# First third of x chunk 0 and the whole of x chunk 1 loaded through ScalarE's DMA queue

## The diff under test

Two loads move from SyncE's queue to ScalarE's: columns 0 to 351 of x chunk 0, and the whole of chunk 1. ScalarE issues them ahead of its first cast. The other loads keep their order on SyncE, and all semaphores and counts stay.

```diff
             load_piece(0, 0)
-            for c in range(3):
+            for c in range(1, 3):
                 rows = slice(c * TC, (c + 1) * TC)
                 sp.dma_start(x_raw[0][:, rows], x_chunks[0][:, rows]).then_inc(x_first_loaded[c], 16)
             load_piece(1, 0)
-            load_x(1)
             load_piece(0, 1)
             load_piece(1, 1)
             for k in range(2, 5):
...
+            act.dma_start(x_raw[0][:, 0:TC], x_chunks[0][:, 0:TC]).then_inc(x_first_loaded[0], 16)
+            act.dma_start(x_raw[1][:, :], x_chunks[1]).then_inc(x_loaded[1], 16)
             piece_high(0, 0)
             x_high(0)
             piece_high(1, 0)
```

## The computation

```python
def project_inputs(x, positions, w_in, b_forget):
    ...
    fq, fk, fv, ff, dq, dk, dv, iq, ik, iw = jnp.split(x @ w_in, points, axis=-1)
...
for l in range(DEPTH):
    fq, fk, fv, flf, dq, dk, dv, iq, ik, iw = project_inputs(yp, pos_p, w_in[l], b_forget[l])
    fox_o = fox_prompt(fq, fk, fv, flf)
    dsa_o = dsa_prompt(dq, iq, iw, dk, dv, ik, topk_prompt)
    mix = jnp.concatenate([fox_o, dsa_o], axis=-1) @ w_out[l]
    yp = post_sublayers(yp, mix, ...)
```

## Baseline

| what | before |
|---|---|
| time, median of 2 runs | 398.72 us (397.68 to 399.77) |
| profiled execution, its own time | 398.47 us |
| its span on the slowest core | 396.2 us (all cores 393.9 to 396.2) |
| PE busy | 378.2 us (96%) |
| ACT busy | 111.3 us (28%) |
| DVE busy | 192.7 us (49%) |
| DMA queue q1 (SyncE) | 69.70 MB |
| DMA queue q10 | 0.07 MB |

### Its profile

One profiled execution on the slowest core, in us unless ns is written; L12 is line 12 of the kernel. 1 busy time (PEld: TensorE's weight loads), 2 busy tenths in 40 slices (PEclk: granted clock), 3 DMA queues, 4 the chain that ended last, 5 costly groups with the idle time before them and its releaser, 6 DMA issues.

```text
span 395.1 us, 7300 instructions; the slowest of 8 cores (393.9 to 396.2 us)
## 1 busy us (share of the span) xinstructions
PE 378.2 (96%) x2971; PEld 343.9 (87%) x2971; DVE 192.7 (49%) x628; ACT 111.3 (28%) x207; POOL 33.6 (9%) x30
## 2 busy tenths in 40 slices
PE   7899999999999999998989999999999999999993
PEld 6799786699999999986656668999999999999992
DVE  2650400399999999996466566254100000001116
ACT  3632023474232132326334464114100000200003
POOL 0000021089421100000000000000000000000000
PEclk9999999999999999999899999999999999999999
DMA  7999041300961245179505740599999998881001
GB/s 167 323 270 280 17 152 49 113 3 3 312 220 56 62 122 166 56 209 307 204 7 169 259 160 2 183 302 315 356 342 318 308 357 286 261 280 52 2 1 55
DMA packets 20704, 70.22 MB, mean 178 GB/s; under 512 B 3352, under 2 KB 4504, under 8 KB 20416
## 3 DMA queue, kind: packets, MB, share of 16 engines
q1 hardware_dynamic: 20640, 69.70, 55.6%
q10 hardware_dynamic: 32, 0.07, 0.1%
HBM read 63.39 MB, written 6.37 MB: 177 GB/s over the span
## 4 chain that ended last, share of the span: by engine, by line
PE 90%; DVE 3%; DMA 2%; ACT 2%; issue 1%; SPq 1%; DVEq 0%
PE pp L1149 34%; PE pp L839 11%; PE pp L841 10%; PE pp L840 10%; PE pp L858 5%; PE pp L993 4%; PE pp L1039 4%; PE pp L1075 3%; DMA x_raw<-in_xT 2%; PE pp L916 1%; PE pp L885 1%; PE pp L1165 1%; ACT probs L700 1%; DVE probs L1447 1%; PE pp L869 1%
## 5 line engine op out<-in xcount | busy, mean ns | idle before, releaser
L839 PE MATMUL pp<-x_hi,w_hi 128*128 128x352 f32 (+1 forms) x264 | 88.0, 333 | 3.4 <-DVE x_lo L1262 1.8
L841 PE MATMUL pp<-x_hi,w_lo 128*128 128x352 f32 (+1 forms) x264 | 84.8, 321 | 0.0
L840 PE MATMUL pp<-x_lo,w_hi 128*128 128x352 f32 (+1 forms) x264 | 84.7, 321 | 0.0
L839 PEld LDWEIGHTS pp<-x_hi,w_hi 128*128 128x128 f32 (+1 forms) x264 | 48.4, 183 | 11.2 <-issue 7.9
L1149 PE MATMUL pp<-hT,w 128*128 128x132 f32 x512 | 58.1, 276 | 0.0
L1149 PEld LDWEIGHTS pp<-hT,w 128*128 128x128 f32 x512 | 57.8, 190 | 0.0
L840 PEld LDWEIGHTS pp<-x_lo,w_hi 128*128 128x128 f32 (+1 forms) x264 | 48.6, 184 | 0.5
L841 PEld LDWEIGHTS pp<-x_hi,w_lo 128*128 128x128 f32 (+1 forms) x264 | 48.4, 183 | 0.5
L1339 DVE TENSOR_SCALAR_CACHE_REDUCE rank<-score,cand 128x1024 f32<-128x1024 f32 x33 | 42.1, 1275 | 0.0
L1622 DVE TENSOR_TENSOR acts<-silu,pp 128x132 f32<-128x132 f32 x19 | 5.6, 293 | 61.6 <-PE pp L1149 61.6
L1149 PE MATMUL pp<-acts,w 128*128 128x132 f32 x308 | 35.0, 276 | 0.0
(11 more groups left out here) (236 smaller groups left out, 499.9 us busy)
## 6 DMA issues: line engine op xcount, KB each, us to landing
w<-in_w_late SPq DMA_DIRECT2D x43, 512.0 KB, 10.8
w_raw<-in_w_in SPq DMA_DIRECT2D x17, 512.0 KB, 6.2
w<-in_w_down SPq DMA_DIRECT2D x14, 512.0 KB, 4.9
w_raw<-in_w_late SPq DMA_DIRECT2D x9, 512.0 KB, 9.7
x_raw<-in_xT SPq DMA_DIRECT2D x7, 528.0 KB, 10.6
w<-in_w_down SPq DMA_DIRECT2D x7, 384.0 KB, 4.0
out_fkT<-fox_kT SPq DMA_DIRECT2D x4, 528.0 KB, 10.1
out_fvT<-vT SPq DMA_DIRECT2D x4, 528.0 KB, 3.8
```

The lines of the kernel that those rows point to most:

```text
L839: nc.tensor.matmul(out, hi[:, k, 0:cols], x_hi[:, k, rows], start=k == 0, stop=False)
L840: nc.tensor.matmul(out, hi[:, k, 0:cols], x_lo[:, k, rows], start=False, stop=False)
L841: mm = nc.tensor.matmul(out, lo[:, k, 0:cols], x_hi[:, k, rows], start=False, stop=k == KD - 1)
```

## On the chip

About level: a run takes 0.46% more time than it did.

The change made the kernel slower by just under half a per cent: 400.53 us (median) against 398.77 us in the runs beside it, ratio 1.0046, 95% interval 1.0033 to 1.0059. Some runs of both kernels took 423 to 441 us, at a lower granted clock on some of the cores; the ratio and its interval leave them out. The profiled execution took 399.57 us, with spans of 395.7 to 397.5 us on the eight cores (before: 393.9 to 396.2).

The account below looks back on a forecast made before the run. Start-up was taken as bound by chunk 2's data arriving, then nearly all by TensorE; 398.7 us minus about 0.5 for chunk 2's earlier products gave 398.2 us, 8 times in 10 between 396.6 and 400.0.

Parts of the forecast that it names:

- The sum: Whole kernel: 398.7 us minus about 0.5 for an earlier start of chunk 2's products gives 398.2 us.
- What the path goes through, before: Start-up: chunk 2's DMA (9.05 us), ScalarE's cast at 13.79, VectorE's subtraction from 14.90, TensorE at 16.31, then nearly all TensorE.
- The issues: Two 0.43 us issues leave SyncE ahead of chunk 2, two go on ScalarE before its first cast; neither on the path.
- Chunk 2 lands 0.3 to 1 us earlier: Early x loads: two queues may fill part of the low early DMA throughput, landing chunk 2 0.3 to 1 us earlier.
- The slow ramp: Early DMA: 69, 225, 79, 196, 192 GB/s in 1.125 us slices, against 339 to 372 later; two queues may fill part.
- Chunk 1 comes no later: Early x loads: chunk 1, on its own queue, overlaps chunk 0's second and third parts and comes no later than before.
- The parts of chunk 0 come a microsecond or two later, and do not set the start of chunk 2's products: Second and third parts: up to a microsecond or two later, not setting 16.31, since TensorE still waits 0.59 us for chunk 2.
- The clock: Start-up: chunk 1's rows crowd out chunk 0's thirds and first weights; TensorE starts late, idles, clocks lower: about 401 us.

## Looking back

### Why the prediction was wrong

It forecast 398.2 us, between 396.6 and 400.0; the time was 400.53 us, slower by 0.46%. The sum took 0.5 us off for an earlier start of chunk 2's products, and that start came 2.06 us later.

The main cause: chunk 1 (528 KB), on a queue of its own, was served beside the second and third parts of chunk 0 (176 KB each) and held them up. On the core looked at, core 4, the third part was cast at 8.99 us instead of 7.13. TensorE goes through its instructions in the order of the program, so it idled, its granted clock fell to 0.50 (1.2 GHz), and the 16 filler instructions that the program has between the third part and the next products took 3.62 us instead of 1.95. The products of chunk 2 then began at 18.70 us instead of 16.64 (medians of eight cores, as are the next two), the start of the index key's rotation, which follows these products, moved from 38.48 to 40.49 us, and the span from 395.1 to 397.0 us. Moving chunk 1 forward in the one old queue, with ScalarE issuing nothing, gave the same loss: 40.56 us and a ratio of 1.0035 (1.0020 to 1.0051). Moving only the first part of chunk 0 to the second queue gave none: 0.9992 (0.9978 to 1.0007).

Point by point:

- **What the path goes through, before.** Said: chunk 2's load, its cast and subtraction, then TensorE. Right for the core that was read. It was not so on every core of that execution: on cores 0, 3, 6 and 7 TensorE did not idle ahead of chunk 2's products at all. On 0, 3 and 6 the grant had already fallen, the fillers took 2.85 to 3.45 us, and there was no slack left to lose.
- **The issues.** Said: two issues on ScalarE cost nothing, as they are off the path. Right as far as tried: with one of them there, ahead of the load of ScalarE's function table, the ratio was 0.9992. Two were not tried alone, but with the change the first part of chunk 0 was cast at 3.71 us, where the kernel before cast it at 4.07.
- **Chunk 2 lands 0.3 to 1 us earlier.** Right: its cast began at 13.18 us instead of 13.79. The slow ramp was also filled: the first ten slices of 1.125 us add up to 2124 GB/s in place of 1911, and 213 x 1.125 is 240 KB more by 11.25 us (the row after is below). What brought the 0.6 us was not taken apart: SyncE also issued chunk 2 earlier, at 3.54 us in place of 4.72. It was worth nothing, as TensorE came to chunk 2 5.7 us after its cast had begun.
- **Chunk 1 comes no later.** Right, and of no use: on the core looked at it landed at about 7.3 us instead of 10.2, but its cast began at 10.21 us in both kernels. ScalarE came to it only after the late third part and the first weights of dk, cast at 9.90 us instead of 8.26.
- **The parts of chunk 0 come a microsecond or two later, and do not set the start of chunk 2's products.** The first half is right (1.86 us), the second is the step that failed: they did set that start. The reason given was that TensorE still waited 0.59 us for chunk 2. That wait is not a bound on how late the earlier data may be; the slack is the distance from the third part's products to those of chunk 2, 16.31 - 8.22 = 8.09 us, less TensorE's own time between them, 6.66 us (the run with the gaps filled shows it, at the full clock without idle time): 1.43 us. A delay of 1.87 us (the third part's products at 10.09 instead of 8.22) is 0.44 us over that even at the full clock. All these are of one core in one execution each.
- **The clock.** The strongest way to slower was named: chunk 1 crowds out the parts, TensorE idles and falls to its lower clock, about 401 us. This is what happened, within half a microsecond, except that TensorE did not start late: the first part's products began at 4.90 us instead of 5.26. The prediction put this outcome outside its range, and the lower clock was the larger part of the loss. On the core looked at, chunk 2's products moved by 2.61 us (16.31 to 18.92): 0.44 us of late data over the slack, and 2.17 us of the same TensorE work done partly at the lower clock, which took 18.92 - 10.09 = 8.83 us in place of 6.66. With the gaps filled by products, the data still late, the clock stayed at 1.00, the start of chunk 2's products came back from 18.70 to 17.24 us (median), 1.46 of the 2.06 us lost, and the ratio fell to 1.0008 (0.9994 to 1.0023). What was left in the time can't be told from none.
- **The fillers.** The sum had no term for them. They were off the path before (dropping them: 0.9996, 0.9983 to 1.0009), and on it with the change (dropping them: 1.0017, 1.0003 to 1.0032, in place of 1.0046).

DMA throughput of the kernel after in 40 slices from 0 to 45 us, core 4:

```profile
GB/s 0 18 273 340 210 143 199 284 331 326 381 364 312 315 338 349 303 291 302 302 209 212 239 240 248 224 211 341 395 385 232 186 183 218 171 149 47 11 0 0
```

Late data and the lower clock are not two separate costs to be added up: with the third part in time, a core whose fillers took 3.21 us at the lower clock still began chunk 2 at 16.29 us. The delay uses up the slack, and then every slow product counts.

On the core looked at, the second and third parts, issued at 1.18 and 1.64 us, landed at 6.2 and 9.0 us, and chunk 1, issued at 1.18 us on the other queue, landed between them at 7.3 us. Three times the bytes took 6.1 us from issue to landing, where the two parts took 5.0 and 7.3; in the one queue of before these had taken 3.8 and 5.0. The Trainium skill says in "DMA: Bandwidth & Descriptors", section "Queues, rings and completion order", that each DMA engine takes turns between the queues that have work, packet by packet. The trace agrees.

The Trainium skill also says there, in the section "Issuing engines are not separate DMA queues", that issuing from several engines "will only save the time on the sequencer it takes to initiate the DMA". For the bytes as a whole that is close to what was measured: chunk 2, behind all the early loads, landed 0.6 us sooner, and two issues of about 0.45 us had left SyncE. For the single loads the second queue did more than that, as the third part landed 1.9 us later and chunk 1 some 2.9 us sooner.

### What to carry to other kernels

A load that moves to a queue of its own is a load moved forward: ask which loads it will now be served beside, and whether those are wanted sooner. Here 528 KB that were needed late went in beside 352 KB that were needed at once. The slack of an in-order engine is the distance between two waits less its own work between them, with fillers counted, not the last idle time ahead of the wait; and where TensorE is left idle in a start-up phase, the work behind the gap is to be priced at the half clock as well. And the slack of one core is not that of all: here three of eight had none before the change.

### What the runs showed of the hardware

Idle TensorE time lost the clock more readily than expected. On core 4 of the kernel before an idle of 0.97 us ahead of the third part cost nothing, the grant staying at 1.00; on cores 0, 3 and 6 of that same execution it fell to 0.50 for about 3 us between 7 and 13 us. With the change all eight cores fell. Sixteen filler instructions in each of the two gaps kept it at 1.00 on all eight.

The granted clock does not show every slow stretch. With chunk 1 alone on the second queue, the fillers took 3.08 us on core 4 and 3.01 us on core 0, and with chunk 1 moved forward in the one queue 3.10 and 2.94 us on cores 1 and 2, where they take 1.95 us at the full clock; on all four the grant was 1.00 throughout the first 20 us. The duration of equal instructions is the surer reading. Why the two differ stays open.

A later stretch goes in steps. From the first rotation of the index key to the first residual the cores of the profiled executions of before, of the change, of the first part alone and of the filled gaps take 210.6 to 210.7, 212.2 to 212.4 or 213.9 to 214.0 us (the differences of two starts), according to whether none, one or two of the windows 180 to 200 and 200 to 220 us show a grant of 0.91. Core 4 of the kernel before had two such windows:

```profile
180.00:200.00 20.00, 17.92 (x144) 0.91 0.57 183
200.00:220.00 20.00, 17.52 (x202) 0.91 0.33 95
```

and after only one:

```profile
180.00:200.00 20.00, 17.92 (x156) 1.00 0.75 239
200.00:220.00 20.00, 17.54 (x206) 0.91 0.34 99
```

One step is 1.6 us, nearly the whole effect of the change, so a single core's span of a single execution can hide or double it; the median core took 212.4 us before and 212.3 us after. On core 4 the change added 2.6 us to the start of the first rotation (38.19 to 40.74) and only 1.0 us to the span. What decides on which cores the grant falls there was not tried and stays open.
